# Reordering the work between the mixer and the first expert of a decoder layer kernel

## The diff under test

- On TensorE and VectorE, tile 0's `squares`, `unit_rows`, `gated`, `turned_rows` and `mixed(0, 0)` come ahead of the state updates and of tile 1's and 2's work.
- State updates 0 and 1 come after `mixed(0, 0)` and `mixed(0, 1)`, 2 and 3 after the logits, 4 after the positions, 5 inside the first `up`. GpSimd prepares the operand of update 2 later, and the scratch places and bank numbers are others.
- The second half of the first gather stands inside the first `up`, behind two of its four units; before it stood ahead of it.
- Ahead of the first `up` TensorE waits for the up biases (64) and three states; the down bias has its own semaphore, awaited at the first `scatter`. The final gain `wfin` is loaded sooner.
- Weight unit 1 has another slot and is loaded together with unit 0; unit 2 no longer waits for state update 2.

The diff, cut to its core (bank numbers and the moved parts' old places are left out):

```diff
--- before.py
+++ after.py
...
         RING = 8
-        WSLOT = [3, 6, 4, 2, 1, 7, 5, 0]
-        ST_BANKS = [(1, 2), (6, 7), (1, 2), (7, 1), (2, 3), (0, 6)]
-
-        OUT = [(0, 0, 0), (0, 1, 4), (2, 0, 6), (2, 1, 7), (1, 0, 1), (1, 1, 2)]
+        WSLOT = [3, 4, 6, 2, 1, 7, 5, 0]
+        ST_BANKS = [(6, 7), (0, 4), (0, 4), (7, 2), (5, 6), (7, 2)]
+
+        OUT = [(0, 0, 1), (0, 1, 5), (2, 0, 6), (2, 1, 7), (1, 0, 0), (1, 1, 4)]
...
             load_unit(0, 0, 0)
+            load_unit(0, 1, 0)
             sp.wait_ge(sems["smr_ok"], 3)
             sp.wait_ge(sems["tri_ok"], 3)
-            load_unit(0, 1, 0)
-            sp.wait_ge(sems["p_up_s"], 3)
...
             sp.wait_ge(sems["p_up_s"], 4)
             load_unit(0, 6, 0)
+            sp.dma_start(wfin, a["rms_final_w"].partition_broadcast(P)).then_inc(sems["ld_ffn"], 16)
             sp.wait_ge(sems["out_done"], 16 * 2)
             load_unit(0, 7, 0)
             sp.wait_ge(sems["yb_ok"], 1)
-            sp.dma_start(yr[0:E_N], a["b_down"][0]).then_inc(sems["ld_bias"], 16)
-            sp.dma_start(wfin, a["rms_final_w"].partition_broadcast(P)).then_inc(sems["ld_ffn"], 16)
+            sp.dma_start(yr[0:E_N], a["b_down"][0]).then_inc(sems["ld_down"], 16)
...
             seq_rows(0)
             g.wait_ge(sems["inv_ok"], 3 + len(INV))
             seq_rows(1)
-            seq_rows(2)
...
                 e8 = slice(8 * t, 8 * t + 8)
                 c.done(g.tensor_tensor(rs8[:, e8], ss8[:, e8], mhalf[:, e8], ALU.pow), "rs8_ok")
-            g.wait_ge(sems["oT_ok"], 6)
             g.wait_ge(sems["p_gch"], 3)
             g.wait_ge(sems["p_smp"], 4)
+            seq_rows(2)
             seq_rows(3)
             seq_rows(4)
...
             c.tick(i, "p_gch")
-            gla_state(1)
-            pe.wait_ge(sems["smr_ok"], 1)
-            heads(bank[6], lambda h: Ut[2][:, h, :], lambda h: vr(2, h), "p_smp", SMP)
-            for h in range(H):
-                i = turn(bank[7][0:SMP, h * P:(h + 1) * P], sqT[:, h % 2, 32 * (h // 2):32 * (h // 2) + 32], P)
-            heads(bank[0], lambda h: AGt[2][:, h, :], lambda h: vgr(2, h), "p_gs", SMP)
-            pe.wait_ge(sems["smr_ok"], 2)
-            heads(bank[6], lambda h: Att[2][:, h, :], lambda h: nr(2, h), "p_smp", SMP)
-
...
+            gla_state(1)
+            pe.wait_ge(sems["smr_ok"], 1)
+            heads(bank[6], lambda h: Ut[2][:, h, :], lambda h: vr(2, h), "p_smp", SMP)
+            for h in range(H):
+                i = turn(bank[7][0:SMP, h * P:(h + 1) * P], sqT[:, h % 2, 32 * (h // 2):32 * (h // 2) + 32], P)
+            heads(bank[0], lambda h: AGt[2][:, h, :], lambda h: vgr(2, h), "p_gs", SMP)
             pe.wait_ge(sems["ch_ok"], 6)
-            pe.wait_ge(sems["gch_ok"], 1)
-            state_update(0)
             turned_rows(0)
-            pe.wait_ge(sems["smr_ok"], 3)
-            state_update(1)
+            pe.wait_ge(sems["smr_ok"], 2)
+            heads(bank[6], lambda h: Att[2][:, h, :], lambda h: nr(2, h), "p_smp", SMP)
+
             pe.wait_ge(sems["w_out"], 16)
             mixed(0, 0)
+            pe.wait_ge(sems["gch_ok"], 1)
             turned_rows(1)
+            pe.wait_ge(sems["smr_ok"], 3)
+            state_update(0)
+            pe.wait_ge(sems["w_out2"], 16)
+            mixed(0, 1)
             turned_rows(2)
+            pe.wait_ge(sems["gch_ok"], 2)
+            state_update(1)
             pe.wait_ge(sems["st_ok"], 1)
-            state_update(2)
-            pe.wait_ge(sems["w_out2"], 16)
-            pe.wait_ge(sems["gch_ok"], 2)
-            mixed(0, 1)
-            pe.wait_ge(sems["st_ok"], 3)
             mixed(2, 0)
             columns(0, 0)
             columns(0, 1)
             mixed(2, 1)
+            pe.wait_ge(sems["st_ok"], 2)
+            mixed(1, 0)
+            columns(2, 0)
+            columns(2, 1)
             pe.wait_ge(sems["ss8_ok"], 2)
             logits(0, 0)
             logits(0, 1)
-            mixed(1, 0)
-            columns(2, 0)
-            columns(2, 1)
-            mixed(1, 1)
             columns(1, 0)
             logits(2, 0)
             logits(2, 1)
+            mixed(1, 1)
             logits(1, 0)
             columns(1, 1)
             logits(1, 1)
+            state_update(2)
             state_update(3)
-            state_update(4)
 
             pe.wait_ge(sems["route_ok"], 1)
             pe.wait_ge(sems["tri_ok"], 3)
...
-            state_update(5)
+            state_update(4)
...
-            def up(i, q, k, odd):
+            def up(i, q, k, odd, first=False):
...
                 for u in range(4):
                     n = 4 * q + u
+                    if first and u == 2:
+                        gather(1, 4)
+                        pe.wait_ge(sems["st_ok"], 4)
+                        state_update(5)
                     if q == 0 and u % 2 == 0:
                         pe.wait_ge(sems["xe_ok"], i * 2 + (u // 2 + 1))
                     s = place(n, odd)
...
-            gather(0, 5)
+            gather(0, 3)
             pe.wait_ge(sems["lg_ok"], 5)
-            gather(1, 4)
-            pe.wait_ge(sems["ld_bias"], 80)
-            pe.wait_ge(sems["st_ok"], 6)
+            pe.wait_ge(sems["st_ok"], 3)
+            pe.wait_ge(sems["ld_bias"], 64)
...
+                up(i, 0, k, odd, first)
                 if first:
+                    pe.wait_ge(sems["st_ok"], 6)
                     pe.wait_ge(sems["gat_ok"], 1)
                     for t in range(NTT):
                         ins = turn(bank[5][0:E_N, TO[t]:TO[t] + TN[t]], gates[0:TN[t], E_N * t:E_N * (t + 1)], TN[t])
                     ins.then_inc(sems["p_gT"], 1)
                     pe.wait_ge(sems["rnd_ok"], 1)
+                    pe.wait_ge(sems["ld_down"], 16)
                 pe.wait_ge(sems["yb_ok"], i * 4 + 1)
                 pe.wait_ge(sems["S_ok"], i + 2)
                 scatter(i)
...
-            squares(1)
+            v.wait_ge(sems["p_smp"], 2)
+            os_ = ot[0:SMP, 2, 0:QK]
...
+            c.done(v.tensor_tensor(vs, vs, vn[0:SMP, 2, :], ALU.add), "smr_ok")
+            squares(0)
+            v.wait_ge(sems["p_ch"], 5)
+            c.done(v.tensor_tensor(sgp[:], sgp[:], bc(egl[:, :, 1:2], P, H, P), ALU.mult), "v_step")
+            c.done(v.tensor_tensor(sgp[:].rearrange("p h d -> p (h d)"), sgp[:].rearrange("p h d -> p (h d)"), bank[1][:], ALU.add), "ch_ok")
+            v.wait_ge(sems["p_ch"], 6)
+            c.done(v.tensor_tensor(o1, o1, bank[5][:], ALU.add), "ch_ok")
+            v.wait_ge(sems["rs8_ok"], 2)
+            unit_rows(0)
+            v.wait_ge(sems["p_smp"], 3)
+            c.done(v.tensor_copy(vn[0:SMP, 2, :], bank[6][0:SMP, :]), "smr_ok")
             gated(0)
+            v.wait_ge(sems["p_gch"], 2)
+            v.wait_ge(sems["og_ok"], 3)
+            for r in range(2):
+                d = ot[:, 1, QK:D].rearrange("p (j r d) -> p j r d", j=2, r=2)[:, :, r, :]
+                i = v.tensor_tensor(d, d, bank[2 + r][:, 0:256].rearrange("p (j d) -> p j d", j=2), ALU.add)
+            c.done(i, "gch_ok")
+            v.wait_ge(sems["p_gs"], 2)
+            og = ot[0:SMP, 2, QK:D]
+            c.done(v.tensor_copy(og, bank[7][0:SMP, :]), "v_step")
+            c.done(v.tensor_tensor(og, og, bank[0][0:SMP, :], ALU.add), "v_step")
+            v.wait_ge(sems["p_smp"], 4)
+            c.done(v.tensor_tensor(os_, os_, bank[6][0:SMP, :], ALU.add), "smr_ok")
             v.wait_ge(sems["p_gch"], 3)
             for j in range(2):
                 i = v.scalar_tensor_tensor(out=slp[:, j, :], in0=slp[:, j, :], scalar=ebl[:, j, 1:2], in1=bank[4][:, j * P:(j + 1) * P],
                                            op0=ALU.mult, op1=ALU.add)
             c.done(i, "gch_ok")
-            squares(2)
+            squares(1)
             v.wait_ge(sems["rs8_ok"], 3)
             unit_rows(1)
+            squares(2)
+            gated(1)
             v.wait_ge(sems["rs8_ok"], 4)
             unit_rows(2)
-            states(0)
-            gated(1)
-            gated(2)
-            states(1)
             v.wait_ge(sems["x_again"], 32)
             residual(0, 0)
-            states(2)
+            states(0)
             v.wait_ge(sems["ld_router"], 48)
...
-            for t, j, b in OUT[1:]:
+            gated(2)
+            residual(0, 1)
+            states(1)
+            for t, j, b in OUT[2:]:
                 residual(t, j)
...
             c.done(v.memset(posm[:], 0.0), "v_step")
+            states(2)
             states(3)
             v.wait_ge(sems["p_pos"], 1)
...
             states(4)
-            states(5)
             v.wait_ge(sems["gexp_ok"], 1)
...
             c.done(v.tensor_copy(rnd[:], cgt[0:1, 0:1]), "rnd_ok")
+            states(5)
 
...
-            rows_in(0, 5, 1)
+            act.wait_ge(sems["p_up_s"], 5)
+            rows_in(0, 3, 1)
             rows_in(1, 4, 2)
```

(67 more changed lines are left out.)

## The program it belongs to

```python
def trunk(x, conv_st, gdn_st, gla_st, ...):
    mix, c_new, g_new, a_new = token_mixers(rmsnorm(x, rms_mix_w[l]), conv_st[l], gdn_st[l], gla_st[l], ...)
    x = x + mix
    x = x + moe(rmsnorm(x, rms_ffn_w[l]).reshape(b * t_len, d), w_router[l], b_router[l],
                w_up[l], b_up[l], w_down[l], b_down[l]).reshape(b, t_len, d)
    return rmsnorm(x, rms_final_w), ...   # and the new conv, gdn and gla states

# inside token_mixers, per head: o, s_new = recurrence(q, k, v, gates, s0)
#   o = gated_rmsnorm(o, norm_w, z);  out = concatenate([o_gdn, o_gla]) @ w_out
# inside moe, per expert e and its rows xe:
#   gu = xe @ w_up[e] + b_up[e];  act = (clip(up) + 1) * gate * sigmoid(1.702 * gate)
#   y = act @ w_down[e] + b_down[e], added to the token's row with its gate
```

## Baseline

| what | value |
|---|---|
| time, median of 3 runs | 1269.99 us (1265.9 to 1274.62) |
| the profiled execution's own time | 1268.15 us |
| its span in the profile | 1266.4 us |
| TensorE (PE) busy | 1215.1 us, 96% of the span |
| VectorE (DVE), ScalarE (ACT), GpSimd (POOL) busy | 379.2, 215.3, 72.5 us |
| DMA over the span | 433.75 MB, mean 343 GB/s |

### One profiled run, no edit

The page is one execution under the profiler, slowest core; times in us unless marked ns, Lnnn a source line. Parts: engine busy times, 40 slices in busy tenths (PEclk is TensorE's granted clock), DMA queues, the critical chain, the costliest instruction groups (busy, mean ns, idle before and its releaser), DMA issues.

```text
span 1266.4 us, 15585 instructions
## 1 busy us (share of the span) xinstructions
PE 1215.1 (96%) x6209; PEld 591.7 (47%) x6209; DVE 379.2 (30%) x802; ACT 215.3 (17%) x522; POOL 72.5 (6%) x115
## 2 busy tenths in 40 slices
PE   6989999999599999999999999999999999999996
PEld 5777887757233434343433434343433424243432
DVE  3675874634030321212130321212130311212123
ACT  2144333412011101010111101010111101010102
POOL 5010103432000000000000000000000000000000
PEclk9999999897799999999999999999999999999999
DMA  9423010447699999999999999999999999999994
GB/s 270 138 84 120 7 68 1 146 171 308 230 399 427 427 427 427 429 428 429 428 427 430 429 427 427 430 429 428 428 430 429 427 429 430 429 427 429 429 429 195
DMA packets 49805, 433.75 MB, mean 343 GB/s; under 512 B 7422, under 2 KB 13898, under 8 KB 25196
## 3 DMA queue, kind: packets, MB, share of 16 engines
q1 hardware_dynamic: 48636, 429.59, 82.0%
q0 software_dynamic: 1136, 3.71, 1.0%
HBM read 428.39 MB, written 4.88 MB: 342 GB/s over the span
## 4 chain that ended last, share of the span: by engine, by line
PE 74%; DMA 19%; DVE 4%; ACT 1%; issue 1%; POOL 0%; DVEq 0%; SPq 0%; POOLq 0%; ACTq 0%
PE bank L971 30%; DMA ring<-in_w_up 13%; PE bank L990 11%; PE bank L950 7%; PE bank L999 4%; PE bank L594 4%; PE bank L535 3%; DMA ring<-in_w_down 3%; PE bank L686 3%; PE bank L864 2%; PE bank L958 2%; DMA out<-ring 1%; PE bank L743 1%; PE bank L765 1%; DMA xb<-in_b_down 1%
## 5 line engine op out<-in xcount | busy, mean ns | idle before, releaser
L971 PE MATMUL bank<-ring,xb 128*64 128x512 f32 x2048 | 450.6, 596 | 6.3 <-DMA ring<-in_w_up 6.3
L971 PEld LDWEIGHTS bank<-ring,xb 128*64 128x64 f32 x2048 | 144.6, 137 | 309.2 <-issue 299.6
L990 PE MATMUL bank<-ring,qkv 128*64 128x512 f32 x1024 | 227.2, 595 | 2.1 <-DMA ring<-in_w_down 1.4
L1487 DVE TENSOR_TENSOR qkv<-qkv,bank 128x512 f32<-128x512 f32 (+1 forms) x102 | 69.7, 683 | 295.0 <-PE bank L950 294.9
L990 PEld LDWEIGHTS bank<-ring,qkv 128*64 128x64 f32 x1024 | 70.7, 137 | 134.3 <-issue 127.7
L950 PE MATMUL bank<-xb,bT 128*128 128x512 f32 (+1 forms) x204 | 97.1, 611 | 1.6 <-DVE xb L1479 0.9
L999 PE MATMUL bank<-rowsel,ob 128*128 128x128 f32 x768 | 92.4, 278 | 0.0
L999 PEld LDWEIGHTS bank<-rowsel,ob 128*128 128x128 f32 x768 | 90.0, 195 | 0.3 <-issue 0.3
L1479 DVE COPY xb<-bank 64x512 f32<-64x512 f32 x16 | 11.1, 694 | 262.4 <-PE bank L990 262.4
L594 PE MATMUL bank<-hT,ring 128*128 128x288 f32 x320 | 81.0, 414 | 0.0
L1466 DVE TENSOR_SCALAR xb<-bank 128x512 f32<-128x512 f32 x32 | 21.8, 682 | 188.3 <-PE bank L535 188.3
(11 more groups left out here) (342 smaller groups left out, 874.4 us busy)
## 6 DMA issues: line engine op xcount, KB each, us to landing
ring<-in_w_up SPq DMA_DIRECT2D x128, 2048.0 KB, 24.3
ring<-in_w_down SPq DMA_DIRECT2D x64, 2048.0 KB, 27.2
ring<-in_w_in SPq DMA_DIRECT2D x7, 2048.0 KB, 8.3
ring<-in_w_out SPq DMA_DIRECT2D x2, 2048.0 KB, 8.4
ring<-in_state_gdn SPq DMA_DIRECT2D x4, 512.0 KB, 10.0
out<-ring POOLq DMA_DIRECT2D x1, 2048.0 KB, 14.2
xb<-in_x_prompt SPq DMA_DIRECT2D x1, 1024.0 KB, 5.6
sls<-in_state_gla SPq DMA_DIRECT2D x4, 256.0 KB, 7.5
```

The costliest lines, as they stand in the source:

```text
L971: last = pe.matmul(bank[2 * q + g][CAP * h:CAP * (h + 1), :], xeT[:, at, q * CAP:(q + 1) * CAP], w[:, kk, g, h, :], start=False, stop=at = ...
L990: last = pe.matmul(bank[5 - q][CAP * h:CAP * (h + 1), :], aTs[q][:, kk, CAP * u:CAP * (u + 1)], w[:, kk, h, :], start=u == 0 and kk == 0, ...
L1487: v.tensor_tensor(d, d, bank[banks[at]][0:TN[t], :], ALU.add).then_inc(sems["sc_ok"], 1)
```

## Timing with the edit

New time over old: 0.989, so faster.

The changed kernel takes 1255.63 us (median of 7 runs, 1251.79 to 1261.38) against 1269.79 us of the kernel before (7 runs, 1265.9 to 1274.62): ratio 0.989, 95% interval 0.9865 to 0.9916, about 14 us less.

A forecast was written before the change was run, and what follows sets the result against it. It took the kernel, where changed, as bounded by TensorE's standstill between routing and first expert, the end set as much by the weight stream. Expert part 8 to 11 us plus about 2 ahead made 12.5 us: 1257.5 us, range 1250 to 1267.

The forecast's parts named there:

- Time and side: Whole kernel: 1257.5 us, range 1250 to 1267; chances 0.47 faster by over 1%, 0.48 within 1%, 0.05 slower by over 1%.
- The standstill and its removal: Between routing and first expert: TensorE stands still behind state store and down bias; first up starts near 318 instead of 335.28.
- TensorE's gain: First expert's up, with half the gathers and one state update inside, ends near 339 to 340, not 351.3: about 11 us.
- The refills: Load queue: down bias, awaiting the memset after the last state update, precedes refills; they begin near 333, 8 us sooner.
- The sum for the expert part: From the routing into the first expert: 8 to 11 us gained, with refills 8 us sooner and running without the gap.
- The end is set by the weight stream as much as by TensorE.: End of the kernel: weight stream and TensorE set it alike; no separate size given.
- The mixer: the term that was mis-sized: Ahead of the routing: one state update of 1.87 us leaves the path, earlier first projection adds a little; about 2 us.
- The other side: First projection lacks updates filling its norm wait; later bias holds up first scatter and refills: 1273 us; slower chance 0.05.

## Review

### Why the prediction held, and which of its terms was off

The main cause of the 14 us: the stream of expert weights sets the end, and the change lets its first refill (the first weight unit loaded into a freed slot of the ring) go out sooner. From the first refill's issue to the last weight's landing it takes 907.8 us before and 908.1 us after, and the span ends 17.5 us later in both. Counted from the last piece of work that both kernels have in common, that issue comes 16.9 us sooner: 8.9 us from the mixer's new order and 8.0 us from the expert part. With the refills alone held back, and TensorE's start of the experts left as in the changed kernel, the ratio to the kernel before went from 0.989 back to 0.9962.

That the forecast time came so near is in part luck. The sum was 12.5 us, 8 to 11 for the expert part and 2 for the mixer; the trace has 8.0 and 8.9. These 16.9 us show as 14 in the medians, and as 12.1 between the two profiled spans, as in the profile of the changed kernel the work ahead of the change happened to take 4.5 us longer.

- **Time and side.** 1257.5 us were forecast, 1255.63 measured, within the range of 1250 to 1267; the ratio of 0.989 lies just beyond the 1% at which faster and no change were given nearly equal chances, and its interval (0.9865 to 0.9916) reaches over it.
- **The standstill and its removal.** The first up was to start near 318 and the standstill to go: it started at 315.38, and the wait for the down bias, 13.6 us of TensorE before, left the chain. Right.
- **TensorE's gain.** Forecast about 11 us, with the first up ending at 339 to 340. It ended at 334.25, since its two halves took 7.09 and 7.02 us and not 16.02 together: TensorE no longer stood still before it, and the clock was 1.00 from 320 to 330, where it had been 0.52 from 330 to 340 before. Counted from the end of the logits the up ended 12.7 us sooner and the refills went out 8.0 sooner. What TensorE gains there beyond the stream it waits off later: its idle time before the up matmuls grew from 6.3 to 10.4 us, nearly all of it for weights.
- **The refills.** The down bias was to stand ahead of the refills and to wait for the memset behind the last state update; refills 8 us sooner. The memset ran from 327.31 to 328.26, the bias went out at 328.29 and the first refill at 328.66; measured from the logits, 8.0 us sooner. Right, mechanism and size. With one refill put ahead of the bias the stretch from the logits to the last landing shrank by another 4.26 us, so this wait still costs.
- **The sum for the expert part.** 8 to 11 us were forecast for it, the upper end by TensorE's gain and a stream without its gap. It came out at the lower end: from the first refill on the stream took no less time, 908.1 against 907.8 us.
- **"The end is set by the weight stream as much as by TensorE."** Too weak: holding the refills back 12.5 us, and nothing else, gave back some 9 us, and one refill issued ahead of the bias, with TensorE's work left alone, brought the last landing 4.26 us nearer to the logits. Behind the first refill the stream moves 427 to 430 GB/s in nearly every slice of the page. TensorE's share of busy time, 96 and 97%, did not tell this. The Trainium skill, "Perfetto Trace Analysis", section "Identifying the Most-Contended Engine", calls matmul busy share a poor measure of how near a kernel is to its limit; the trace agrees, as TensorE is 97% busy in the changed kernel and a later refill alone still moves the end. The Trainium skill, "DMA: Bandwidth & Descriptors", section "Bandwidth", puts the ceiling of the ports through which a core's DMA engines reach SBUF at 435 GB/s, and holds that for loads from HBM a lower limit of about 358 binds; the 427 to 430 measured here lie just under the first and above the second, so the measurement decides.
- **The mixer: the term that was mis-sized.** Forecast about 2 us, the 1.87 us of one state update that leaves the path and a little from the earlier first projection. Measured 8.9 us in the trace, and with the mixer's new order alone, the waits ahead of the first up put back, the kernel still ran at 0.9937 of the time before (8 us less; 5 by the medians). Besides that update, the first projection took 7.11 us instead of 9.31, and two state updates 1.98 and 1.87 instead of 3.65 and 3.71, 5.7 us together. These go with the clock; the other 1.3 us are not put down to single rows. In the kernel before:

```profile
...
243.86 3.65 PE bank L848 x16
...
249.41 3.71 PE bank L848 x16
253.12 9.31 PE bank L864 x16
...
```

```profile
...
240.00:244.00 4.00, 3.80 (x35) 2.87 (x32) 2.85 (x6) 0.12 (x1) 1.67 (x1) 1.00 0.01 0
244.00:248.00 4.00, 4.00 (x19) 3.77 (x20) 3.42 (x5) 2.76 (x19) 0.19 (x2) 0.50 0.56 117
248.00:252.00 4.00, 4.00 (x19) 3.67 (x18) 3.12 (x6) 2.01 (x14) 2.20 (x2) 0.50 1.10 379
252.00:256.00 4.00, 4.00 (x10) 2.23 (x9) 2.37 (x4) 0.00 (x0) 1.87 (x1) 0.50 0.99 422
...
```

The third number from the end is the granted clock (DMA share and GB/s stand behind it): 0.50, the lower of the two levels, 1.2 GHz, from 244 to 256. In the changed kernel, from 240 to 276, it is 1.00 throughout; so it is in the same stretch of work in all four kernels with the new order that were profiled, one execution each, and in none of the three with the old. The prediction had the profile with these slow rows and did not count them: its sum has no term for the clock. What of the old order takes the clock is open. It is not the two state updates: with only these moved behind the projection the clock fell to 0.50 all the same, 15.1 us behind the common group as in the kernel before, and the projection took 9.48 us. Ahead of the fall all three kernels with the old order run the small matmuls of the samples' tile (32*32, 240.20 to 243.66 in the kernel before); in the new order eight transposes for tile 0 lie between the last two groups of these. No run tests whether that is what keeps the clock.

- **The other side.** A way to a loss was named too: the first projection without work that fills the wait for its norm, and a later bias that holds up the first scatter and the refills, 1273 us. In the changed kernel neither came: TensorE waits a little, 3.73 and 3.62 of 4 us busy from 244 to 252, but the clock holds; the refills go out sooner; and the first scatter follows the up with 0.68 us of idle time, spent on ScalarE and not on the bias. With only the two updates moved, and the bias as before, the wait for the norm and a lower clock did make the mixer's stretch longer, 76.7 us against 71.7; the 1273.63 us of its one execution lie within the scatter of the kernel before (1265.9 to 1279.79).
- **The parts do not add up.** By the ratios the mixer's order alone brings 8 us, the expert part alone 12, both 14; by the trace, from the common group to the last landing, 10.2, 9.6 and 16.7. In the whole change state update 5 lies inside the first up, so the memset, the down bias and the refills come later: the first refill 32.6 us after the logits, against 24.2 with the expert part alone in the old order.

### What to carry to other kernels

Where a stream of weights runs at its limit to the end, the time is the issue of its first free-running transfer plus nearly a constant (907.6 to 908.1 us in four kernels here, and 905 to 913 in the three whose first refills were held back or whose first went out well ahead of the others): look for what that issue waits for on its queue, small transfers ahead of it among them, before counting TensorE's idle time. Read the granted clock beside a slow row before taking its time as the work's cost; an order of work that keeps the clock up can be worth more than the work it removes. Compare two traces from the last piece of common work, not from the span's start.

### What the runs showed of the hardware

The same TensorE work ahead of the change, up to the last group of 40 delta rule matmuls that all kernels have in common, took from 228.7 to 241.2 us in seven profiles, 12.5 us apart, nearly the size of the effect. From 200 to 220 us the granted clock was 1.00 in the kernels that reached this group at 228.74, 228.81 and 230.05 us, and 0.83, 0.79, 0.81 and 0.71 in those that reached it at 233.35, 237.68, 238.03 and 241.21. The scatter of one kernel's runs goes with the clock too: of the changed kernel's seven, the fastest (1251.79 us) had a mean granted clock of 0.989 and the slowest (1261.38 us) 0.980; with the expert part undone, four runs from 1260.0 to 1262.2 us had 0.980 to 0.983 and six from 1266.7 to 1270.3 us 0.974 to 0.976.

In the kernel before the clock fell at 244 us, after rows with TensorE busy 3.80 to 4.00 of 4 us, stood at 0.50 while the rows show 4.00 of 4.00, and came back within the first projection, between 257 and 258. With only the two state updates moved it fell while TensorE waited (2.18 of 4 us busy, clock 0.65), stayed at 0.50 in the next row (2.03 of 4) and came back within the projection too. The Trainium skill, "TensorE: Matmul & The Clock Gate", section "Part 1", says that the throttled state is the default and activity releases it. The trace agrees in the rise, which comes while the projection runs without a stop. The falls do not bear it out: they come 15.1 us behind the common group both where TensorE then waits and where its rows stay busy.
